# First layer's experts: one-hot operands made right after the scores, the last picks among the dense tiles

### What is the reference?

```python
def chunk(hc):
    q = (hc @ w_query).reshape(PEER_CHUNK, PEER_HEADS, 2, D_KEY // 2)
    s = jnp.einsum('chpd,hpnd->chpn', q, sub_keys).astype(jnp.float32)
    s_top, i_top = lax.top_k(s, PEER_TOPK)                 # 8 heads x 2 lists, 16 of 128 keys
    cand = (s_top[:, :, 0, :, None] + s_top[:, :, 1, None, :]).reshape(...)
    cand_id = (i_top[:, :, 0, :, None] * N_KEYS + i_top[:, :, 1, None, :]).reshape(...)
    best, pos = lax.top_k(cand, PEER_TOPK)
    eid = jnp.take_along_axis(cand_id, pos, axis=-1)       # 128 experts per token
    gate = jax.nn.softmax(best, axis=-1)
    u = jnp.take(u_tab, eid, axis=0)
    act = jax.nn.gelu(jnp.einsum('chkd,cd->chk', u, hc)) * gate
    v = jnp.take(v_tab, eid, axis=0)
    return jnp.einsum('chk,chkd->cd', act, v)
```

### What was edited?

VectorE makes the one-hot operands at once, without `route_rest` ahead of them and without row steps among them. `route_rest` is split over the dense tiles 1 to 4, behind the `weigh_all` of each, so that the ids of the first x tile are complete in tile 4. The 256 row steps are spread over the tiles from 6 on, and the routing of the second x tile moves four tiles later. ScalarE's exponential for the first gates moves to tile 1.

```diff
--- before.py
+++ after.py
@@ -1494,7 +1494,7 @@
 
         NE, HALF = NKEY, NKEY // 2
         NB, NQ = S // TB, HALF // FIRSTS
-        IN_BUILD = 5
+        REST_AT, FIRST_STEP = 1, 6
         ALL = 2 * COLS
         uslot = wring[:, 0, 0:3072].rearrange("p (s k n) -> p s k n", s=3, k=KD)
         acc = wring[:, 0, 3072:4096]
@@ -1505,14 +1505,11 @@
         late = self.later_gates
         act_, ids, keyrow = hT[:, 0:3, 0:S], self.ids, self.rstd[:, 0:NKEY]
 
-        def steps_at_build(b):
-            return b * IN_BUILD // NB
-
         def steps_at(e):
-            return IN_BUILD + e * (ALL - IN_BUILD) // NE
+            return max(0, e - FIRST_STEP) * ALL // (NE - FIRST_STEP)
         turn_after = next(e for e in range(NE) if steps_at(e + 1) > COLS + RING - 1)
 
-        L_AT, L_STEP, SUMS_AT, H_AT, TAIL_AT = 2, 2, 35, 36, 53
+        L_AT, L_STEP, SUMS_AT, H_AT, TAIL_AT = 6, 2, 39, 40, 57
         EID0 = 9 + 2
         EID1 = EID0 + 3 + 16 * 5 + 2 + H1 * 5 + 9 + 2
         names = [f"u{i}" for i in range(RING)] + [f"v{i}" for i in range(RING)]
@@ -1689,12 +1686,12 @@
 
                 copy_h(0)
                 copy_h(1)
-                exp_gate(0, 1)
                 for b in range(NB):
                     copy_gates(b)
-                    gelu_rows(steps_at_build(b), steps_at_build(b + 1))
                 for e in range(NE):
                     gelu_all(e)
+                    if e == REST_AT:
+                        exp_gate(0, 1)
                     if e == TAIL_AT:
                         exp_gate(1, 2)
                     gelu_rows(steps_at(e), steps_at(e + 1))
@@ -1703,13 +1700,16 @@
             def _(dve):
                 v = nc.vector
 
-                def route_rest():
-                    self.route_shift(dve, shifted, 0)
-                    for i in range(3):
-                        self.route_pick(dve, routed, i)
-                    self.route_ids(dve, routed, l, 0)
-                    assert routed.n == EID0
-                    self.route_gate(dve, routed, exped, 0, 1)
+                def route_rest(e):
+                    if e == REST_AT:
+                        dve.wait_ge(gfull.sem, NB)
+                        self.route_shift(dve, shifted, 0)
+                    if REST_AT <= e < REST_AT + 3:
+                        self.route_pick(dve, routed, e - REST_AT)
+                    if e == REST_AT + 3:
+                        self.route_ids(dve, routed, l, 0)
+                        assert routed.n == EID0
+                        self.route_gate(dve, routed, exped, 0, 1)
 
                 def route_x(e):
                     if e == L_AT:
@@ -1800,12 +1800,11 @@
                         done(dve, v.scalar_tensor_tensor(x, ps[:, k // 2, (k % 2) * S:(k % 2 + 1) * S],
                                                          mod[:, 5 * KD + k, 1:2], x, ALU.mult, ALU.add), added)
 
-                route_rest()
                 for b in range(NB):
                     make(b)
-                    steps(steps_at_build(b), steps_at_build(b + 1))
                 for e in range(NE):
                     weigh_all(e)
+                    route_rest(e)
                     route_x(e)
                     steps(steps_at(e), steps_at(e + 1))
                 for n in range(ALL - RING, ALL):
```

### Where does the old version spend its time?

The page is one execution under the profiler, slowest core; times in us unless marked ns, Lnnn a source line. Parts: engine busy times, 40 slices in busy tenths (PEclk is TensorE's granted clock), DMA queues, the critical chain, the costliest instruction groups (busy, mean ns, idle before and its releaser), DMA issues. The chain is left out here.

```text
span 4810.9 us, 46712 instructions
## 1 busy us (share of the span) xinstructions
PE 3697.3 (77%) x15562; PEld 2893.0 (60%) x15562; DVE 2523.4 (52%) x4910; ACT 614.0 (13%) x1633; POOL 1343.3 (28%) x1156
## 2 busy tenths in 40 slices
PE   5677988469998999957963434545999797998798
PEld 2335877458777777735851111214886686886587
DVE  0136557897787666745557877663434201333301
ACT  0223011120000000013110001101012101001200
POOL 0026000115665566604006777772000000000000
PEclk8687999799999999977985766668987899997799
DMA  9401844349999999920918999997841343752242
GB/s 337 145 14 44 236 132 117 107 148 409 409 409 376 409 409 409 408 99 19 255 70 315 364 368 354 395 364 252 300 138 43 111 151 115 270 178 79 88 149 96
DMA packets 549959, 1093.62 MB, mean 227 GB/s; under 512 B 29524, under 2 KB 315220, under 8 KB 548982
## 3 DMA queue, kind: packets, MB, share of 16 engines
q1 hardware_dynamic: 398168, 549.92, 33.4%
q0 software_dynamic: 147456, 536.94, 28.8%
q10 hardware_dynamic: 4128, 4.19, 0.3%
HBM read 1074.16 MB, written 16.78 MB: 227 GB/s over the span
## 5 line engine op out<-in xcount | busy, mean ns | idle before, releaser
L2284 PE MATMUL ps<-hT,wring 128*128 128x256 f32 x2816 | 621.6, 382 | 32.8 <-PEq L134 32.5
L1897 PE MATMUL ps<-gv,diag 128*128 128x512 f32 x512 | 305.8, 763 | 424.5 <-DMA gv<-in_v_tab,eid 189.9
L2284 PEld LDWEIGHTS ps<-hT,wring 128*128 128x128 f32 x2816 | 539.6, 192 | 109.1 <-issue 34.7
L1633 POOL DMA_INDIRECT gu<-in_u_tab,eid x256 | 347.4, 1357 | 838.1 <-DVE gate L1280 494.7
L1598 PE MATMUL ps<-hT,wring 128*128 128x256 f32 x2048 | 482.9, 390 | 75.9 <-DVE hT L1753 74.1
L1897 PEld LDWEIGHTS ps<-gv,diag 128*128 128x128 f32 x512 | 123.8, 250 | 604.8 <-issue 420.7
L1598 PEld LDWEIGHTS ps<-hT,wring 128*128 128x128 f32 x2048 | 388.9, 193 | 163.4 <-DVE hT L1753 111.0
L1591 PE MATMUL ps<-hT,wring 128*128 128x256 f32 x2048 | 464.8, 380 | 1.4 <-ACT G L1674 1.4
L1591 PEld LDWEIGHTS ps<-hT,wring 128*128 128x128 f32 x2048 | 390.5, 191 | 54.9 <-issue 1.6
L1777 DVE SCALAR_TENSOR_TENSOR wring<-gv,wgt,wring 128x1024 f32<-128x1024 f32 x254 | 326.4, 1285 | 113.1 <-DMA gv<-in_v_tab,eid 105.5
L1760 DVE CUSTOM_DVE_ANT_0 gu<-gu,htok 128x1024 f32<-128x1024 f32 x256 | 313.2, 1223 | 117.1 <-DMA gu<-in_u_tab,eid 114.7
(11 more groups left out here) (304 smaller groups left out, 4606.4 us busy)
## 6 DMA issues: line engine op xcount, KB each, us to landing
wring<-in_u_first SPq DMA_DIRECT2D x128, 512.0 KB
wring<-in_v_tab SPq DMA_DIRECT2D x128, 512.0 KB
wring<-in_w_mod SPq DMA_DIRECT2D x24, 2048.0 KB, 13.0
lslot<-in_ada_w SPq DMA_DIRECT2D x32, 1536.0 KB, 10.8
wring<-in_ffn_w_gate SPq DMA_DIRECT2D x44, 1024.0 KB, 7.4
wring<-in_ffn_w_up SPq DMA_DIRECT2D x44, 1024.0 KB, 9.9
wring<-in_ffn_w_down SPq DMA_DIRECT2D x44, 1024.0 KB, 5.1
wring<-in_w_in SPq DMA_DIRECT2D x72, 512.0 KB, 6.6
```

What stands on the lines that cost most here:

```text
L1633: nc.gpsimd.indirect_dma_start(gu[:, n % RING, :], None, ub, bass.IndirectOffsetOnAxis(ap=eid[:, n // COLS, n % COLS:n % COLS + 1], axis=0 ...
L1897: m = nc.tensor.matmul(ps[:, mixed_banks(t) + b, :], diag[:, s, i, :], gv[:, BYDVE + i, b * 512:(b + 1) * 512], start=first, stop=last)
L2284: m = nc.tensor.matmul(ps[:, 4 + 2 * s + n, q * S:(q + 1) * S], up_slot(s, q)[:, k, n * P:(n + 1) * P], hT[:, k, 0:S], start=k == 0, stop= ...
```

### What were the times without the change?

| what | value |
|---|---|
| median of 3 runs | 4774.84 us (4763.28 to 4785.33) |
| profiled execution, its own time | 4812.71 us |
| its span from first to last instruction | 4810.9 us |
| build: first one-hot operand made | at 934.74 us |
| dense tiles: first and last start of an up product | 1057.0 and 2049.3 us |
| busy share of the span: PE, DVE, ACT, POOL | 77%, 52%, 13%, 28% |

### What did the forecast say?

The build was taken as bound by VectorE, the dense tiles by transfers at 409 GB/s. Shorter build -22, later rows +18 and lost room +19 gave +15 us: 4789 us, range 4768 to 4808 us.

### What happened to the run time?

New time over old: 1.0025, so close to no change.

| | before | after |
|---|---|---|
| median of 17 runs each | 4778.78 us | 4789.13 us |
| ratio, after to before | | 1.0025, 95% interval 1.0015 to 1.0035 |
| profiled execution, its own time | 4812.71 us | 4787.04 us |
| expert stage, from the request for the row of keys to the dense residual | 918.1 to 2067.2: 1149.1 us | 913.1 to 2077.7: 1164.6 us |
| of it, build (to the first up product) | 138.9 us | 119.3 us |

The changed kernel is 0.25% slower, 12 us of 4779 (7 to 17). One of its 17 runs was slow, 5462.17 us at a granted clock of 0.697, and the ratio leaves it out. The two profiled spans run the other way, because this execution of the kernel before was 36 us longer in the code behind the stage, which the change doesn't touch (4810.9 - 2067.2 = 2743.7 us against 4785.3 - 2077.7 = 2707.6 us). So the stage is compared from its own start: it is 15.5 us longer.

What follows compares the result with a forecast made beforehand.

Steps and rivals of the forecast that it cites:

- a shorter build: Expert stage of the first layer, VectorE-bound one-hot build: the dense tiles were to start some 22 us earlier.
- more bytes in a saturated stretch: Dense tiles: fourteen rows (nine of u, five of v), 7.3 MB, no longer fetched in the build, were to cost 18 us.
- room lost there: Dense tiles before the ids are ready in tile 4, about 32 us: 7.9 MB of transfer room lost, 19 us.
- The earlier start: Start of the build: first one-hot operand made about 14 us earlier, some 2 us after the row of keys is requested.
- The five row steps: In the build: five dots and one sum, 7.4 us of VectorE, all said to come off the build's path.
- The rival: Dense tiles keep pace of products and weights; 22 us and some 5 us of waits saved, about 4748 us; faster by over 0.5%: 0.12.

### Why was the prediction right?

The forecast was 15 us slower, 4789 us, as the sum of a shorter build (the making of the gate matrix), more bytes in a saturated stretch and room lost there. The changed kernel takes 4789.13 us, 12 us more by the ratio of 1.0025 (1.0015 to 1.0035), and its expert stage is 15.5 us longer in the profiles. The mechanism was right. That the sum came so close is in part luck: the build's gain and the bytes' cost were both put 2 to 3 us too high, and these errors cancel.

- **Main cause: the 128 dense tiles of this stage run at the pace of the transfers, and the change fetches the first rows later.** Fourteen rows are no longer fetched in the quiet build, and for the first 31.7 us of dense tiles none is asked for. In the kernel before the rate lies at 404 to 409 GB/s in eight of the nine windows of 100 us that begin 100 us into the tiles (370 GB/s in the ninth). When only 65.5 MB of table loads were left out of that kernel, it took 4658.37 us, 120 us less. In two variants of the changed kernel, both without the last picks and with made-up row numbers, the time fell from 4802.39 to 4780.64 us when the gathers started ahead of the build, with row steps from tile 0, and not in tile 4 with steps from tile 6.
- **The build was said to get 22 us shorter; it got 19.6 us shorter** (138.9 to 119.3 us). The earlier start gave 14.9 us (the first operand comes 1.8 and not 16.6 us after the request for the keys), a little more than the 14 forecast. The five row steps gave the remaining 4.7 us, not 7.4 us: with them alone taken out of the kernel before, the build fell by 5.3 us. VectorE's time was not saved one for one: in that run it was busy 7.2 us less in the build, but it waited 5.5 us there and not 3.7 us.
- **Fourteen rows, 7.3 MB or 18 us, were to come into the saturated stretch.** The count was right: 14 of the 512 gathers had left in the build, and none leave there now. The bytes were a little lower, because two of the fourteen left in the last 1.5 us of the build (1055.50 and 1056.79 us) and moved their rows in the dense tiles before, too: the build moves 6.3 MB less than it did, 15 us.
- **Nineteen us of transfer room were to be lost before the ids are ready.** The first gather leaves 31.7 us after the first up product, as forecast (about 32). In the first 100 us of dense tiles the unused room is 23.1 us (246 and 383 GB/s in the two halves) against 3.3 us (382 and 409 GB/s): 19.8 us more. This term was right.
- **The rival was that the tiles keep the pace of products and weights, so that the saving stays.** With the 65.5 MB left out of both kernels, the stage is 1041.4 us without the change and 1038.5 us with it, and the times are 4658.37 and 4658.29 us. So where the transfers are not the limit the change is harmless; yet the 19 us of build don't stay saved there either, since TensorE then waits 28.1 us for VectorE in the dense tiles and not 11.5 us. Nothing here supports the rival's time of 4748 us.

The dense tiles' transfers held 408 to 409 GB/s for hundreds of us at a time. The Trainium skill ("DMA: Bandwidth & Descriptors", section "Where 436 GB/s comes from") says of transfers from HBM to SBUF that "the HBM side (~358) binds". The trace doesn't agree: it shows 409 GB/s. The same page of the Trainium skill has a table of single-core transfers (section "Measured (HBM→SBUF, 128 partitions, SWDGE, issued from GpSimd)") with 425 GB/s for a 16 MB load, and the trace is nearer to that.

Left open: what the change would bring if the true ids were ready early without VectorE's picks; every variant with early gathers used made-up row numbers.

### What carries over to other kernels?

Where a stage runs at the transfers' ceiling, count what a change does to the bytes inside it and to the time in which nothing asks for bytes: work saved in the quiet stage ahead is given back if that stage was also where transfers ran for free. Here 19.6 us saved in the build cost 35 us of transfer time. And starting a gather early helps only as far as its consumer takes the rows: with four rows of each table held, 14 us of other VectorE work among the first row steps kept the transfers at 280 GB/s in the first 50 us, against 347 without that work and 246 with late ids.

### What did the runs show of the hardware?

- The busy share of the transfer engines is no proof of a ceiling. With 65.5 MB of table loads left out of the kernel before it was 1.01, 0.97 and 0.99 at 389, 378 and 376 GB/s, in three windows in which TensorE was busy 694.69 of 700 us. The rate that stays the same from slice to slice, 409 GB/s here, says more.
- Which rows a gather reads may change the rate. With row numbers that are multiples of 64 (256 KiB apart, at most 256 different rows) three kernels moved 396 to 406 GB/s, at a share of 1.01 to 1.03, where three kernels with the true ids moved 408 to 409. The size differed by run (406 in one, 396 to 400 in two on another chip), and no run here tells the distance of the rows from their being few and often repeated.
